# Fewer tiles of x among the first weight chunks, and the next token block transposed beside the last two projection sums

## The edit

Of x only tiles 0 to 3 are loaded among the chunks of w_ada, behind chunks 9, 11, 13 and 15. Tiles 4 to 15 follow once 14 chunks are cast; a tile whose buffer was in use waits until the tile before it in that buffer is scaled. The squares and scalings of tiles 0 to 3 move to the last chunks and behind them. Those of block tb+1 move into block tb: on ScalarE two squares behind the eviction of the first sum and two behind that of the second; on VectorE all four scalings ahead of the block's even quads. TensorE has no quads in the first two sums of a block, and one behind every second matmul in the last two.

```diff
-                    if k % 2 == 1:
-                        tt = k // 2
-                        if tt >= 4:
-                            sp.wait_ge(s_xs, tt - 3)
-                        load_x(tt)
-                sp.wait_ge(s_wcd, DC)
-                sp.wait_ge(s_wca, DC)
-                for tt in range(8, NT):
-                    if tt >= 10:
+                    if k >= 8 and k % 2 == 1:
+                        load_x((k - 9) // 2)
+                sp.wait_ge(s_wcd, 14)
+                sp.wait_ge(s_wca, 14)
+                for tt in range(4, NT):
+                    if tt < 8:
+                        sp.wait_ge(s_xs, tt - 3)
+                    elif tt >= 10:
                         sp.wait_ge(s_xs, tt - 1)
                     load_x(tt)
...
-                            if i % 4 == 3 and tb + 1 < NB:
+                            if q >= 2 and i % 2 == 1 and tb + 1 < NB:
                                 quad(nq)
...
-                    if k % 2 == 1:
-                        square(k // 2)
+                    if k >= 11 and k % 2 == 1:
+                        square((k - 11) // 2)
...
+                square(3)
                 act.wait_ge(s_mod, 2)
                 for n in range(1, DC, 2):
                     h_odd(n)
                 for tb in range(NB):
                     nq = DC * (tb + 1) + 1
                     for q in range(4):
-                        if tb + 1 < NB:
-                            h_odd(nq)
-                            h_odd(nq + 2)
-                            nq += 4
+                        if q >= 2 and tb + 1 < NB:
+                            for _r in range(4):
+                                h_odd(nq)
+                                nq += 2
                         evac(4 * tb + q)
-                        if tb < 2:
-                            square(8 + 4 * tb + q)
+                        if q < 2 and tb + 1 < NB:
+                            square(4 * tb + 4 + 2 * q)
+                            square(4 * tb + 5 + 2 * q)
...
-                    if k % 2 == 0 and k >= 2:
-                        scale_x(k // 2 - 1)
+                    if k >= 12 and k % 2 == 0:
+                        scale_x((k - 12) // 2)
...
-                scale_x(7)
+                scale_x(2)
+                scale_x(3)
...
                 for tb in range(NB - 1):
-                    nq = DC * (tb + 1)
-                    for q in range(4):
-                        h_even(nq)
-                        h_even(nq + 2)
-                        nq += 4
-                        if tb < 2:
-                            scale_x(8 + 4 * tb + q)
+                    for tt in range(4 * tb + 4, 4 * tb + 8):
+                        scale_x(tt)
+                    for n in range(DC * (tb + 1), DC * (tb + 2), 2):
+                        h_even(n)
```

## The computation

```python
mod = jax.nn.silu(c) @ w_ada[l] + b_ada[l]
shift, scale, gate = jnp.split(mod, 3, axis=-1)
h = _rmsnorm(x, norm_gain[l]) * (1.0 + scale[:, None, :]) + shift[:, None, :]
proj = jnp.einsum('bsd,de->bse', h, w_in[l])
a_u, a_v, a_z, b_q, b_k, b_v, b_z, g_a, g_b = jnp.split(proj, SPLIT_POINTS, axis=-1)
...
out = m @ w_out[l]
x = x + gate[:, None, :] * out
return _rmsnorm(x, final_norm_gain)
```

## Where the time went without the edit

| | before |
|---|---|
| time, median of 3 runs | 3334.18 us (3330.16 to 3335.41) |
| the profiled execution | 3328.89 us, span 3327.4 us |
| busy TensorE / VectorE / ScalarE | 92% / 43% / 34% |
| granted TensorE clock by core | 0.992 to 0.994 |
| last tile of the first eight of x landed | 152.70 us |
| first projection matmul | 164.77 us |
| first projection matmul of block 3 | 236.73 us |

### One profiled run, no edit

The page is one execution under the profiler, slowest core; times in us unless marked ns, Lnnn a source line. Parts: engine busy times, 40 slices in busy tenths (PEclk is TensorE's granted clock), DMA queues, the critical chain, the costliest instruction groups (busy, mean ns, idle before and its releaser), DMA issues.

```text
span 3327.4 us, 47331 instructions; the slowest of 8 cores (3317.7 to 3327.4 us)
## 1 busy us (share of the span) xinstructions
PE 3061.6 (92%) x16524; PEld 1502.5 (45%) x16524; DVE 1427.7 (43%) x2143; ACT 1137.9 (34%) x2071; POOL 496.8 (15%) x769
## 2 busy tenths in 40 slices
PE   0289898989898989898999999999999999999998
PEld 0144454545454545444444444444444444444443
DVE  1227878778787878785101322222000021111243
ACT  2444555555555555554214333332111100000011
POOL 0002021212121212110000000000000022222343
PEclk9999999999999999999999999999999999999999
DMA  9933141404041322221332424335765654446862
GB/s 297 285 94 37 25 49 17 55 14 58 13 52 21 45 30 35 33 45 31 80 51 26 64 45 62 54 54 105 171 110 99 164 116 89 92 89 122 204 226 114
DMA packets 250309, 280.49 MB, mean 84 GB/s; under 512 B 6880, under 2 KB 227424, under 8 KB 241504
## 3 DMA queue, kind: packets, MB, share of 16 engines
q0 software_dynamic: 181776, 109.09, 26.4%
q1 hardware_dynamic: 68304, 168.36, 15.3%
HBM read 329.89 MB, written 56.62 MB: 116 GB/s over the span
## 4 chain that ended last, share of the span: by engine, by line
PE 84%; DMA 5%; DVE 4%; issue 4%; SPq 1%; ACT 1%; DVEq 0%; POOL 0%; POOLq 0%; ACTq 0%
PE psall L813 13%; PE psall L672 13%; PE psall L676 13%; PE psall L847 8%; PE psall L886 7%; PE psall L775 7%; PE psall L866 7%; PE psall L874 7%; DMA wch<-w_ada 3%; PE psall L704 3%; PE psall L726 2%; DVE Sb L1178 2%; PE psall L715 2%; DMA xt<-x 1%; SPq L449 1%
## 5 line engine op out<-in xcount | busy, mean ns | idle before, releaser
L676 PE MATMUL psall<-hT,ring 128*128 128x512 bf16 x2560 | 641.8, 381 | 9.6 <-DVE hT L1137 7.2
L672 PE MATMUL psall<-ring,hT 128*128 128x512 bf16 x2048 | 495.2, 380 | 0.0
L813 PE MATMUL psall<-hT,ring 128*128 128x512 bf16 x2048 | 447.2, 379 | 1.1 <-ACT XY L1041 1.1
L1162 DVE SCALAR_TENSOR_TENSOR Sb<-dist,psall 128x512 f32<-128x512 f32 (+3 forms) x640 | 370.6, 603 | 146.7 <-PE psall L704 140.3
L676 PEld LDWEIGHTS psall<-hT,ring 128*128 128x128 bf16 x2560 | 242.6, 98 | 255.4 <-issue 19.3
L847 PE MATMUL psall<-hT,ring 128*128 128x512 bf16 x1536 | 336.3, 381 | 9.0 <-DVE scbB L1282 5.5
L1166 DVE TENSOR_REDUCE nm<-Sb 128x1 f32<-128x128 f32 (+15 forms) x256 | 329.3, 1286 | 26.4
L976 ACT ACTIVATE Sb<-Sb,nm 128x128 bf16<-128x128 f32 (+15 forms) x256 | 307.2, 1200 | 46.6 <-DVE nm L1166 46.2
L813 PEld LDWEIGHTS psall<-hT,ring 128*128 128x128 bf16 x2048 | 199.0, 98 | 235.7 <-issue 1.6
L672 PEld LDWEIGHTS psall<-ring,hT 128*128 128x128 bf16 x2048 | 194.5, 98 | 195.2 <-issue 1.8
L1088 ACT ACTIVATE junk<-xo 128x2048 bf16<-128x2048 f32 x16 | 30.6, 1910 | 637.3 <-POOL xo L611 637.3
(11 more groups left out here) (114 smaller groups left out, 2926.8 us busy)
## 6 DMA issues: line engine op xcount, KB each, us to landing
ring<-w_in POOLq DMA_DIRECT2D x48, 1024.0 KB, 19.3
wch<-w_ada SPq DMA_DIRECT2D x16, 2048.0 KB, 31.6
ring<-w_in POOLq DMA_DIRECT2D x12, 2048.0 KB, 17.8
xt<-x SPq DMA_DIRECT2D x16, 1024.0 KB, 18.7
sg<-sgT SPq DMA_DIRECT2D x64, 256.0 KB, 3.9
xo<-x SPq DMA_DIRECT2D x16, 1024.0 KB, 6.6
y<-xo SPq DMA_DIRECT2D x16, 1024.0 KB, 5.0
sgT<-gst SPq DMA_DIRECT2D x28, 512.0 KB, 2.9
```

The source lines that it names most:

```text
L672: ins = pe.matmul(p_, lhsT=hT[:, tb, k, r * 128:(r + 1) * 128], rhs=sl[:, k, :], start=(k == 0), stop=(k == DC - 1))
L676: ins = pe.matmul(p_, lhsT=sl[:, k, off:off + 128], rhs=hT[:, gr[3], k, :], start=(k == 0), stop=(k == DC - 1))
L813: ins = pe.matmul(p_, lhsT=slab[n % 2][:, k, off:off + 128], rhs=hT[:, 2 * hf + q % 2, k, :], start=(k == 0), stop=(k == DC - 1))
L1162: dve.scalar_tensor_tensor(out=Sb[i][c][:, 512 * b:512 * b + n], in0=dist[:, x0:x0 + n], scalar=slopes[h], in1=ps[2 + p % 3][:, 0:n], op0= ...
```

## Expected

The prediction took the front to be bound by DMA and the projection blocks by late scaled tiles. 27.6 us more in three blocks, less 11.5 us at the front, made 16.1 us slower: 3350 us, range 3342 to 3357.

## Measured

New time over old: 1.0054, so slower.

The changed kernel takes 3351.38 us (3349.39 to 3352.68, three executions). The ratio to the kernel before is 1.0054, with a 95% interval of 1.0031 to 1.0077: 18 us slower (0.0054 x 3334), between 10 and 26. In some executions of every kernel the cores of one die, or of both, have a lower granted clock and take longer (in one of the changed kernel 0.83 to 0.84 in place of 0.99, and 3845.86 us); all times here are of the other executions. The executions that were profiled took 3349.39 us after and 3328.89 us before; the slowest core has a span of 3347.9 us after, 3327.4 us before, core 7 in both.

What follows compares the result with a forecast made beforehand.

Steps and rivals of the forecast that it cites:

- The main cause: Projection blocks 0 to 2: TensorE waits at a block's first transpose for all four scaled tiles; 27.6 us more than before.
- 29.2 + 35.2 + 35.2 = 99.6 us: Forecast times of projection blocks 0, 1 and 2: fourth tile ready after 15.1, 21.1 and 21.1 us, then 14.1 us each.
- Less x in the first queue: Front, bound by DMA: four tiles of x fewer in the queue, 4.19 MB at 324 GB/s, save 13.0 us.
- Projection starts 11.5 us earlier: End of the front: 13.0 us saved on loads, less 1.5 us for squares and scalings of tiles 2 and 3.
- Net 16.1 us: Whole kernel: 27.6 us lost in three projection blocks, 11.5 us gained at the front, so 16.1 us slower.
- The strongest way to the other side: Projection blocks: tiles scaled before TensorE asks, no stall, only the shorter front counts, 3323 us; faster by over 0.2%: chance 0.04.

## Review

### Why the prediction was right in its time, and where a step missed

The change takes four tiles of x out of the loads ahead of the projection, and moves the squares and scalings of a token block into the block before it, and its transposes among the last two of that block's four sums. The forecast was 3350 us (3342 to 3357), slower; measured were 3351.38 us and a ratio of 1.0054 (1.0031 to 1.0077).

**The main cause, predicted and shown.** The changed kernel is slower because TensorE meets a block's first transpose before the four tiles are scaled. ScalarE squares them behind the evictions of the running block, and in blocks 1 and 2 two of the tiles are not even loaded until the other two are scaled. In the profile TensorE waits 36.4 us for scaled tiles in three stops, the longest 15.0 us. Forecast for the three blocks: 29.2 + 35.2 + 35.2 = 99.6 us; measured on core 7: 28.25 + 36.51 + 34.63 = 99.39 us. Each block is within 1.4 us of its forecast, and these errors nearly cancel. (On the mean of the eight cores 99.0 us, where the kernel before has 72.9.) Loading two tiles of each of the last two blocks into two early buffers that are free by then, so that no load waits for a scaling of its own block, took 12.2 us off the three blocks, and the kernel took 3339.48 us in a single execution. Squaring and scaling the tiles a block ahead in addition cut the wait for scaled tiles to 2.0 us and the blocks to 77.3 us, and the kernel was as fast as before (ratio 0.9997, 0.9967 to 1.0027). The bottleneck is thus the order of work on ScalarE and in the load queue, though ScalarE is busy for only 34% of the span of the kernel before.

**Less x in the first queue: right as far as the loads.** The prediction took 13.0 us from 4.19 MB at 324 GB/s. The last product with w_ada (the weights of shift and scale, which x shares its load queue with) ended 14.6 us earlier on core 7 (152.9 to 138.3 us).

**Projection starts 11.5 us earlier: missed, the step that failed.** It starts 9.6 us earlier on the mean of the cores but 0.65 us on core 7, the slowest of the profiled execution. The step assumed that x was the last thing to land. The identity matrix, which every transpose needs, landed with it: 32 KB, behind the 4 MB read of the first weight slab on GpSimd's queue. In the kernel before it landed on core 7 at 152.9 us, 0.2 us behind x, and TensorE waited 0.3 us for it. In the changed kernel the fourth tile was scaled at 143.53 us (142.24 + 1.29) and TensorE, waiting for the identity, started to transpose at 156.16 us. Issued first, the identity landed within 4.3 us, and the transposes started 5.4 to 5.9 us after the last product with w_ada on every core. The projection then started 11.2 us earlier than in the kernel before on the mean of the cores (163.7 to 152.5 us), so the 11.5 us are what the shorter queue gives once the identity is out of the way. By that edit alone the kernel took 3349.79 us (3347.32 to 3350.09), too close to 3351.38 to call. The chain of waits of the kernel before named x and not the identity; its table of waits has the 0.3 us, and what would come of them could not be read from either.

**Net 16.1 us: on the core that sets the time, so close only because two errors offset.** Core 7: 27.4 more in the blocks, 0.65 less in the front, 26.8 behind; 6.3 of it returned later (5.2 in the later gate sums), 20.5 left. The prediction had 27.6 - 11.5 and nothing returned. The front missed its term by 10.9 us, and that 6.3 of them came back is luck: core 7 of the kernel before has a wait of 3.5 us for an eviction there and in the changed kernel none, while other cores have it in either kernel. What decides which core gets it is open. Averaged over the cores the sum holds better: 26.1 more in the blocks, 9.6 less in the front, 16.5 behind, of which 15.6 are left in the mean span (3323.25 to 3338.81 us); the medians of the whole time differ by 17.2.

**The strongest way to the other side was real, and not this kernel.** It said that with tiles scaled before TensorE asks for them only the shorter front counts, 3323 us. With two more buffers, squares and scalings a block ahead and no scaling among VectorE's copies, the kernel took 3318.30 and 3323.93 us. Its sum is another than the one forecast: the projection started 7.1 us earlier than in the kernel before (the identity still late), and the three blocks took 66.3 us, 6.6 less than before. With the identity first as well, it took 3312.93 and 3314.90 us (ratio 0.9940, 0.9920 to 0.9960). So the gain at the front is sound, and the packed transposes are where the scaled tiles are early and no scaling stands among the copies. In the kernel before with the transposes alone moved they are not: TensorE waited 15.6 us for VectorE's copies out of PSUM, and the kernel took 3339.43 us (ratio 1.0014, 1.0002 to 1.0026).

### What to carry to other kernels

When work moves closer to its use, follow one item through every in-order engine and buffer to its consumer and add up the chain. Here the sum over three blocks (in each: first sum, eviction, squares, scaling, load, square, scaling) gave 99.6 us for a measured 99.39, while the busy shares said nothing of it. When a load is taken out of a queue that bounds a stage, list everything else the next stage waits for, waits of 0.3 us too, because the next one takes over (here it grew to 17.9 us). Issue small constants ahead of large loads on the same queue: 32 KB landed after 138 to 152 us behind 4 MB, and after 3.4 to 4.3 us ahead of them. A scaling that waits for another engine should not stand between copies out of PSUM (the memory TensorE writes to) that TensorE waits for: TensorE waited 10.7 us for the copies with the scalings between them, and 2.8 us with the scalings ahead of the copies and behind them (the squares moved with them).

### What the runs showed of the hardware

The sync engine's loads (x and w_ada) go through the queue that the profile calls hardware, GpSimd's (the first weight slab, then the identity) through the one it calls software. The two took turns, packet for packet. Traffic of the kernel before, core 7, 30 to 130 us (queue, packets, MB, share of 16 engines):

```profile
q1 hardware_dynamic: 2550, 31.04, 89.7%
q0 software_dynamic: 2550, 1.30, 12.2%
```

The same of the changed kernel:

```profile
q1 hardware_dynamic: 2354, 31.14, 89.9%
q0 software_dynamic: 2354, 1.20, 11.3%
```

The two queues pass the same number of packets, 2550 to 2550 and 2354 to 2354 (2387 to 2390 on core 0 of the changed kernel), whatever the sizes: a packet is 12.2 KB on average on the one (31.04 MB / 2550) and 0.5 KB on the other (1.30 MB / 2550). So the slab, 2 MB written in small packets, and the identity behind it needed 4272 turns: that many software packets had passed by the time the identity landed, in both kernels. The trace has the packets of x at 8 KB and those of w_ada at 16 KB. The change took packets of x out of this stretch (741 before, 387 after) and left the large ones of w_ada: 31.14 MB then came in 2354 packets, 13.2 KB each, fewer turns in the same 100 us, and the software queue moved 8% less (1.20 for 1.30 MB). Less data in the one queue did not help the other; while that queue was full, it was slower. Why the identity of the changed kernel landed 151.9 us after its issue on core 7, and 138 to 146 us after it on the others, is open.

The Trainium skill, page "DMA: Bandwidth & Descriptors", section "Queues, rings and completion order", says that each DMA engine goes round robin between the queues that have work for it, a packet at a time. The trace agrees, by what the profile counts as a packet: 2550 and 2550 over 100 us.

A stop of TensorE costs more than itself. Behind the 15 us stop of block 1 of the changed kernel the first four pairs of 128x512 matmuls took 0.85 us each instead of 0.43, and the granted clock was 0.77 over the block, in which TensorE was busy for 20.27 us. The first block of the kernel before did as many matmuls and transposes in 17.71 us at a clock of 1.00, 2.6 us less:

```profile
164.77:187.54 22.77, 17.71 (x128) 9.74 (x129) 8.12 (x14) 15.51 (x20) 1.66 (x3) 1.00 0.86 164
```
